# A decoder block on eight cores: first loads in another order, zeros multiplied at the start, additions ahead of rests, five more splits on GpSimd, the last chunk in halves

## The diff under test

At the start the loads come in another order (unit 0 front ahead of the small table; unit 1 front only after four tiles of x; unit 1 back after all of x for t = 0), ACT and DVE split in that order, and PE takes the four half units one after the other, four d each, for t = 0. Ahead of that it multiplies a zeroed piece of `kh` 16 times into a bank that nobody reads yet. The first `add_down` stand ahead of `gated_rest`, and the splits between them are spread differently. POOL takes the rests of the last four units of the output projection and of the first of the last stage; the slot `R_H + 1` comes two places earlier in `RAW_FIRST`. DVE's last two head rests go ahead of a unit, `residual(0)` too, and one unit moves to d = 4. From chunk 5 on fewer units are split ahead. The last chunk's gate and up are computed for one tile of 128 columns (gate and up side by side, 256) after the other, and turned and multiplied by `down` apart.

```diff
@@ -187,6 +187,8 @@
...
+WARM = 16
 HI, LO = block_hi_order(), block_lo_order()
@@ -227,7 +229,7 @@
...
-RAW_FIRST = [R_TMP, R_AHEAD, R_AHEAD + 1, R_H, RING[0], RING[1], R_H + 1, RING[2], RING[3]]
+RAW_FIRST = [R_TMP, R_AHEAD, R_AHEAD + 1, R_H, R_H + 1, RING[0], RING[1], RING[2], RING[3]]
 RAW_CYCLE = [R_TMP, R_H + 2, R_H + 3, R_AHEAD, R_H + 4, R_AHEAD + 1, R_H, RING[0], RING[1], R_H + 1, RING[2], RING[3]]
@@ -259,8 +261,9 @@
...
-BEFORE_SILU = [10, 13, 20, 28] + [min(6 * c + 11, 6 * CHUNKS) for c in range(4, CHUNKS)]
-BEFORE_TURN = [11, 18, 25, 32] + [min(6 * c + 14, 6 * CHUNKS) for c in range(4, CHUNKS)]
+BEFORE_SILU = [10, 13, 20, 28, 35, 39] + [min(6 * c + 7, 6 * CHUNKS) for c in range(6, CHUNKS)]
+BEFORE_TURN = [11, 18, 25, 32, 38, 42] + [min(6 * c + 10, 6 * CHUNKS) for c in range(6, CHUNKS)]
...
@@ -268,7 +271,7 @@
 def lo_by_pool(n):
-    return U_Q <= n < U_WO + 4
+    return U_Q <= n <= U_FFN2
@@ -459,6 +462,13 @@
...
             return (d + 4) % DT
+        def last_half(f, up):
+            return ps[:, 4 + f, P * up:P * (up + 1)]
+        def last_turned(f):
+            return ps[:, 2 + f, 0:P]
...
@@ -644,15 +654,20 @@
...
+            def load_end(n, end):
+                done = front_in[n] if end == 0 else raw_in[(LANE_GATE, LANE_UP)[n]]
+                sp.dma_start(br[:, UNIT_SLOT[n] + end, :], stream[n, :, (FRONT, BACK)[end]]).then_inc(done, 16)
+            load_end(0, 0)
             sp.dma_start(consts[:, :], smalls).then_inc(g_in, 16)
-            for n in range(2):
-                sp.dma_start(br[:, UNIT_SLOT[n], :], stream[n, :, FRONT]).then_inc(front_in[n], 16)
             for t in range(2):
...
                     if t == 0 and d == DT // 2:
-                        for n in range(2):
-                            sp.dma_start(br[:, UNIT_SLOT[n] + 1, :], stream[n, :, BACK]).then_inc(raw_in[(LANE_GATE, LANE_UP)[n]], 16)
+                        load_end(1, 0)
+                        load_end(0, 1)
                     sp.dma_start(h[:, d:d + 2, th(t)], xT[:, d:d + 2, th(t)]).then_inc(x_in[t][d // 2], 16)
+                if t == 0:
+                    load_end(1, 1)
                 if t == 0:
...
@@ -712,9 +727,8 @@
...
             lo_part(U_V)
-            for n in range(U_V + 1, U_FFN2):
-                if lo_by_pool(n):
-                    lo_part(n)
+            for n in range(U_V + 1, U_FFN2 + 1):
+                lo_part(n)
                 if n == U_WO + 3:
...
@@ -787,16 +801,19 @@
...
             nc.scalar.activation(eps_col[:, 1:2], eps_col[:, 0:1], ACT.Sqrt)
-            for n in range(2):
-                act.wait_ge(front_in[n], 16)
-                nc.scalar.activation(bh[:, UNIT_SLOT[n], :], br[:, UNIT_SLOT[n], :], ACT.Copy).then_inc(block_hi, 1)
+            def end_hi(n, end):
+                act.wait_ge(front_in[n] if end == 0 else raw_in[(LANE_GATE, LANE_UP)[n]], 16)
+                slot = UNIT_SLOT[n] + end
+                nc.scalar.activation(bh[:, slot, :], br[:, slot, :], ACT.Copy).then_inc(block_hi, 1)
+            end_hi(0, 0)
             act.wait_ge(g_in, 16)
...
                 if d == 4:
-                    for n in range(2):
-                        act.wait_ge(raw_in[(LANE_GATE, LANE_UP)[n]], 16)
-                        nc.scalar.activation(bh[:, UNIT_SLOT[n] + 1, :], br[:, UNIT_SLOT[n] + 1, :], ACT.Copy).then_inc(block_hi, 1)
+                    end_hi(1, 0)
+                    end_hi(0, 1)
                 norm_hi("ffn1", 0, d)
+            end_hi(1, 1)
             for d in range(DT):
...
@@ -1088,7 +1105,7 @@
...
-            for c in range(CHUNKS):
+            for c in range(CHUNKS - 1):
                 for n in units_before_silu(c):
...
@@ -1102,6 +1119,22 @@
...
+            act.wait_ge(f2["mul"], CHUNKS - 2)
+            for f in range(2):
+                act.wait_ge(f2["gu"], 4 * (CHUNKS - 1) + f + 1)
+                nc.scalar.activation(silu_out[:, f, :], last_half(f, 0), ACT.Silu, scale=sm[:, S_N3 + 4:S_N3 + 5]).then_inc(f2["silu"], 1)
+                if f == 0:
+                    for n in range(U_FFN2 + BEFORE_TURN[CHUNKS - 2], UNITS - 2):
+                        hi_part(n)
+                act.wait_ge(f2["turn"], CHUNKS + f)
+                if f == 0:
+                    act.wait_ge(f2["down"], 2 * (CHUNKS - 2))
+                nc.scalar.activation(qh[:, f, :], last_turned(f), ACT.Copy).then_inc(f2["hi"], 1)
+                if f == 0:
+                    hi_part(UNITS - 2)
+                    hi_part(UNITS - 1)
         @block.vector
...
@@ -1133,18 +1166,21 @@
...
             nc.vector.memset(ones[:, :], 1.0 / ATT).then_inc(const_ready, 1)
-            for n in range(2):
-                s = UNIT_SLOT[n]
-                dve.wait_ge(block_hi, HI["front", n])
+            nc.vector.memset(kh[:, 0, 0:512].bitcast(F32), 0.0).then_inc(const_ready, 1)
+            def end_lo(n, end):
+                s = UNIT_SLOT[n] + end
+                dve.wait_ge(block_hi, HI[("front", "back")[end], n])
                 nc.vector.tensor_tensor(bl[:, s, :], br[:, s, :], bh[:, s, :].bitcast(F32), ALU.subtract).then_inc(block_lo, 1)
+            end_lo(0, 0)
             dve.wait_ge(g_in, 16)
...
                 if d == 4:
-                    for n in range(2):
-                        s = UNIT_SLOT[n] + 1
-                        dve.wait_ge(block_hi, HI["back", n])
-                        nc.vector.tensor_tensor(bl[:, s, :], br[:, s, :], bh[:, s, :].bitcast(F32), ALU.subtract).then_inc(block_lo, 1)
+                    end_lo(1, 0)
+                    end_lo(0, 1)
                 norm_lo("ffn1", 0, d)
+            end_lo(1, 1)
             for d in range(DT):
...
@@ -1294,20 +1330,21 @@
...
             gate_product(2, 1)
-            gated_rest(2, 0)
-            gated_rest(2, 1)
             for q in range(16):
...
                 if q == 1:
+                    gated_rest(2, 0)
+                if q == 4:
                     key_lo(X_T1)
-                if q == 4:
+                if q == 8:
+                    gated_rest(2, 1)
+                if q == 9:
                     sums_lo(PLAIN, "s34")
-                if q == 7:
+                if q == 12:
                     key_lo(X_T3)
-                if q == 10:
+                if q == 14:
                     key_lo(X_T4)
-                if q == 12:
-                    a22_lo(PLAIN)
+            a22_lo(PLAIN)
...
@@ -1583,7 +1620,7 @@
...
-            for step, n in HEAD_STEPS:
+            for step, n in HEAD_STEPS[:-3] + HEAD_STEPS[-2:] + HEAD_STEPS[-3:-2]:
                 {"probs": probs_lo, "head": head_lo, "weights": lo_part}[step](n)
@@ -1593,13 +1630,13 @@
...
+            residual(0)
             lo_part(AFTER_HEADS)
-            residual(0)
-            lo_part(AFTER_HEADS + 1)
             for d in range(DT):
...
                 if d == 4:
+                    lo_part(AFTER_HEADS + 1)
                     lo_part(AFTER_HEADS + 2)
...
@@ -1631,6 +1668,20 @@
...
                 turned_lo(c)
+            dve.wait_ge(f2["turn"], CHUNKS - 2)
+            for f in range(2):
+                dve.wait_ge(f2["silu"], CHUNKS + f)
+                nc.vector.scalar_tensor_tensor(out=y[:, f, :], in0=last_half(f, 1), scalar=sm[:, S_N3 + 4:S_N3 + 5], in1=silu_out[:, f, :],
+                                               op0=ALU.mult, op1=ALU.mult).then_inc(f2["mul"], 1)
+                if f == 0:
+                    for n in range(U_FFN2 + BEFORE_TURN[CHUNKS - 2], UNITS - 2):
+                        lo_part(n)
+                if f == 1:
+                    lo_part(UNITS - 1)
+                dve.wait_ge(f2["hi"], CHUNKS + f)
+                nc.vector.tensor_tensor(ql[:, f, :], last_turned(f), qh[:, f, :].bitcast(F32), ALU.subtract).then_inc(f2["lo"], 1)
+                if f == 0:
+                    lo_part(UNITS - 2)
             for c in range(2):
...
@@ -1685,21 +1736,29 @@
...
-            pe.wait_ge(block_lo, LO["front", 1])
-            for t in range(2):
-                for d in range(DT):
-                    if t == 0 and d == DT // 2:
-                        pe.wait_ge(block_lo, LO["back", 1])
-                    pe.wait_ge(norms["ffn1"][f"lo{t}"], d + 1)
-                    for g in range(2):
-                        mm = plain(g, t, d)
-                        if d == DT - 1:
-                            mm.then_inc((g_done if g == 0 else u_done)[t], 1)
-                    if t == 1 and d == 3:
-                        pe.wait_ge(c_in, 32)
-                        norm_stats("ffn1", 0)
-                    if t == 1 and d == 5:
-                        norm_scales("ffn1", 0)
+            pe.wait_ge(const_ready, 3)
+            for _ in range(WARM):
+                nc.tensor.matmul(ps[:, 7, :], kh[:, 0, 0:P], kh[:, 0, 0:512], start=True, stop=True)
+            for end in range(2):
+                for g in range(2):
+                    pe.wait_ge(block_lo, LO[("front", "back")[end], g])
+                    for d in range(4 * end, 4 * end + 4):
```

(53 more changed lines are left out.)

## The computation

```python
h = h + 0.5 * _swiglu(_rms(h, ffn1_norm), ffn1_w_gate, ffn1_w_up, ffn1_w_down)
u = _rms(h, mix_norm) @ w_in                    # q, k, v, conv a, conv gate
attn = dilated causal attention of 8 heads (3 patterns, weighted by log-sum-exp)
conv = silu(layernorm(depthwise conv, width 31, of a * sigmoid(gate)))
h = h + concatenate([attn, conv]) @ w_out
h = h + 0.5 * _swiglu(_rms(h, ffn2_norm), ffn2_w_gate, ffn2_w_up, ffn2_w_down)
# _swiglu(x, g, u, d) = (silu(x @ g) * (x @ u)) @ d;  _rms: x * rsqrt(mean(x*x) + 1e-6) * gain
```

## Baseline

| what | value |
|---|---|
| median of 2 runs | 729.85 us (729.58 to 730.11) |
| profiled execution | 728.53 us, its span (core 1) 726.7 us |
| spans of the cores | 724.9 to 726.7 us |
| PE busy | 706.3 us (97%), 4175 matmuls |
| DVE / ACT / POOL busy | 610.7 / 337.8 / 50.3 us |
| first matmul of core 1 | 9.71 us |
| PE's share of the chain that ended last | 80%; DVE 10%, DMA 6% |

### Its profile

How to read it: one execution, slowest core, us unless ns; L and a number is a source line. 1 busy time by engine, 2 the same in 40 slices (tenths; PEclk the granted TensorE clock), 3 DMA queues, 4 the chain that set the end, 5 groups by cost and what they waited for, 6 DMA issues and landing times.

```text
span 726.7 us, 10993 instructions; the slowest of 8 cores (724.9 to 726.7 us)
## 1 busy us (share of the span) xinstructions
PE 706.3 (97%) x4175; PEld 667.4 (92%) x4175; DVE 610.7 (84%) x1060; ACT 337.8 (46%) x484; POOL 50.3 (7%) x32
## 2 busy tenths in 40 slices
PE   4999999999999999999999999999999999999987
PEld 4899999999999999999999999999888778788876
DVE  4989897979979797998979798889996569799883
ACT  5864333322333332323333233387523748888772
POOL 0020000000000000000000000004920500000000
PEclk9999999999999999999999999999999999999999
DMA  8432031232212232221222221327730327989991
GB/s 231 142 114 72 5 113 59 87 87 56 84 65 88 59 88 87 81 82 42 88 59 87 87 87 28 115 78 203 211 129 1 114 90 221 330 256 338 326 330 53
DMA packets 32468, 88.52 MB, mean 122 GB/s; under 512 B 3616, under 2 KB 5920, under 8 KB 32416
## 3 DMA queue, kind: packets, MB, share of 16 engines
q1 hardware_dynamic: 32272, 87.46, 38.4%
q10 hardware_dynamic: 144, 0.36, 0.1%
HBM read 87.28 MB, written 0.52 MB: 121 GB/s over the span
## 4 chain that ended last, share of the span: by engine, by line
PE 80%; DVE 10%; DMA 6%; issue 2%; ACT 1%; SPq 1%; ACTq 0%; DVEq 0%
PE ps L1643 26%; PE ps L1645 26%; PE ps L1644 26%; DMA h<-in_stream 4%; DVE wl L1111 3%; DVE xl L1111 1%; DMA h<-in_xT 1%; DVE acc L584 1%; PE ps L1928 1%; DVE xl L1130 1%; ACT wh L744 1%; PE ps L1956 1%; DVE h L1182 1%; DVE xraw L1201 0%; SPq L655 0%
## 5 line engine op out<-in xcount | busy, mean ns | idle before, releaser
L1643 PE MATMUL ps<-xoh,bh 128*128 128x352 f32 x604 | 196.6, 325 | 9.7 <-DVE xol L1130 9.7
L1645 PE MATMUL ps<-xoh,bl 128*128 128x352 f32 x604 | 195.1, 323 | 0.0
L1644 PE MATMUL ps<-xol,bh 128*128 128x352 f32 x604 | 194.8, 322 | 0.0
L1643 PEld LDWEIGHTS ps<-xoh,bh 128*128 128x128 f32 x604 | 114.3, 189 | 9.7 <-issue 9.7
L1643 PE MATMUL ps<-kh,bh 128*128 128x352 f32 x376 | 121.5, 323 | 1.6 <-DVE h L1182 1.3
L1644 PE MATMUL ps<-kl,bh 128*128 128x352 f32 x376 | 121.1, 322 | 0.0
L1645 PE MATMUL ps<-kh,bl 128*128 128x352 f32 x376 | 120.9, 321 | 0.0
L1644 PEld LDWEIGHTS ps<-xol,bh 128*128 128x128 f32 x604 | 114.5, 190 | 0.0
L1645 PEld LDWEIGHTS ps<-xoh,bl 128*128 128x128 f32 x604 | 114.4, 189 | 0.0
L1182 DVE SCALAR_TENSOR_TENSOR h<-ps,h 128x352 f32<-128x352 f32 x176 | 84.8, 519 | 15.9 <-PE ps L1645 15.9
L1643 PEld LDWEIGHTS ps<-kh,bh 128*128 128x128 f32 x376 | 70.6, 188 | 3.0 <-issue 1.9
(11 more groups left out here) (260 smaller groups left out, 1281.9 us busy)
## 6 DMA issues: line engine op xcount, KB each, us to landing
wraw<-in_stream SPq DMA_DIRECT2D x48, 512.0 KB, 6.1
br<-in_stream SPq DMA_DIRECT2D x69, 256.0 KB, 4.3
h<-in_stream SPq DMA_DIRECT2D x26, 512.0 KB, 11.1
br<-in_stream SPq DMA_DIRECT2D x24, 512.0 KB, 3.3
ahead<-in_stream SPq DMA_DIRECT2D x12, 512.0 KB, 10.3
a<-in_stream SPq DMA_DIRECT2D x19, 256.0 KB, 4.6
tmp<-in_stream SPq DMA_DIRECT2D x6, 512.0 KB, 9.1
h<-in_xT SPq DMA_DIRECT2D x8, 352.0 KB, 8.7
```

What stands on the lines that cost most here:

```text
L1643: nc.tensor.matmul(o, lhs_hi, rhs_hi, start=start, stop=False)
L1644: nc.tensor.matmul(o, lhs_hi, rhs_lo, start=False, stop=False)
L1645: return nc.tensor.matmul(o, lhs_lo, rhs_hi, start=False, stop=stop)
```

## Forecast, written ahead of the run

TensorE was taken as the bound, 706.3 of 726.7 us. Core 3, then slowest, sums 726.5 + 1.6 - 1.3 - 0.3 - 2.6 + 0.5 = 724.4, 2.3 below the old span: 727.5 against the median; range 725.0 to 729.9.

## Timing with the edit

The edit hardly moved the run time (-0.43%).

The changed kernel takes 726.87 us (median of 9 runs), the kernel before 729.83 (median of 8): a ratio of 0.9957, 95% interval 0.9946 to 0.9968. That is 3.0 us less by the medians and 3.1 by the ratio, and at 2% no change. The profiled execution of after took 726.63 us.

A forecast was written before the change was run, and what follows sets the result against it.

The forecast's parts named there:

- Rival 1: At the start: clock stays full through the longer wait, or statistics come with less; 726.0 us, chance 0.25.
- Start: Up to the first statistics matmul: its time stays, PE only waits longer, about 3 us; 0 before the clock.
- Clock: Behind the statistics wait: every core loses clock; 0 for core 1, which paid already, +1.6 us for core 3.
- a second slow stretch: Behind the statistics wait: upper bound of the clock loss, +1.6 us on each core.
- First additions: Near 67 us: additions ahead of the rests remove PE's waits for `h`; -1.4 us core 1, -1.3 core 3.
- Five units: From about 602 to 614 us: five splits moved from DVE to GpSimd cost nothing; `tmp` refill goes to 614.
- Heads: Near 622.95 us: head's rest no longer behind units 4 and 5, -0.8 us; residual ahead of unit 6, -0.2.
- Gain's rest: Near 629 us, at d = 4: a second DVE split makes a new PE wait of +0.7 us.
- `ql` waits: Last stage: shorter look-ahead removes both early PE waits for `ql`; -2.2 us core 1, -2.6 core 3.
- Last chunk: End of last stage: halves add +0.3 in matmuls, -0.2 in the chain, +0.4 in switches and output; +0.5 us.
- Rival 3: From 602 to 614 us: GpSimd splits block DVE's probability and head rests; 731 to 734.5 us, chance 0.05.

The follow-up runs named there:

- start_as_before: Changed kernel with the old order of first loads, copies, rests and matmuls and no zeros at the start: 724.92 us, ratio 0.9944 to the kernel before.
- z_adds_as_before: Changed kernel plus eight zero matmuls ahead of the first statistics matmul, with first additions behind the rests again: 723.5 us, +1.8 against the same without that reversal.
- z_ahead_as_before: Changed kernel plus eight zero matmuls before the first statistics matmul, with the last stage's old split look-ahead: 723.8 us, +2.1 against the same without that reversal.
- no_zeros: Changed kernel without its 16 matmuls of zeros at the start, new start order kept: 725.88 us, ratio 0.9958 to the kernel before.

## Looking back

### Why the prediction was right, and where it was not

The forecast of 727.5 us is 0.6 above what was measured, and its mechanism is the one that is seen: gains of several us in the program, given back in part by the clock behind a longer wait. Rival 1 (726.0) is nearly as near in the number, but its reason, a start that pays, is shown false by `start_as_before`. The nearness of the number is in part luck: the slowest core was forecast at 724.4 us and came at 724.5, but it is another core, and a clock term that was too small there is in part balanced by a last-chunk term that did not come and by gains in the program that were larger (core 3 gained 5.2 us where 3.7 were forecast without the clock). By its steps:

- **Start, 0.** Right. The statistics matmul stayed at 23.9 and 23.5 us. The wait grew to 1.65 to 2.9 us on seven cores, not to 3 on all; core 2 waited 0.54, as its clock had fallen earlier.
- **Clock, +1.6 on every core that hadn't paid.** The mechanism is right, the size is not. Four of eight cores in the profile paid two stretches, 2.7 us by the count on core 0. The prediction had this in its bounds ("a second slow stretch"). Cores 1 and 6 paid one stretch there and core 2 one near 11.5 us. And core 3, for which it was charged, did not pay; core 0 took its place as the slowest. Core 3 was forecast at 724.4 and came at 721.3; core 0 at 724.5 holds the time.
- **First additions, -1.4 and -1.3.** Right in place, and about -1.6 (the stage went from 558.1 to 556.4, and `z_adds_as_before` gives 1.6).
- **Five units, 0.** Right, and the refill of `tmp` went to 614.26 us where 614 was said. But so is more than was said: the change of owner could have been left out.
- **Heads, -0.8 and -0.2.** -0.63 together: the wait for the head's rest is gone, its restart of 0.15 did not come on top. The step that failed is the residual: its wait is 0.35, where it was 0.36. It went ahead of unit 6's split, but unit 5's, moved behind the heads, now stands in the same place ahead of it; the prediction counted the one move and not what the other put there.
- **Gain's rest, +0.7.** 0.41 and its restart, 0.55.
- **`ql` waits, -2.2 and -2.6.** Right: 2.1 in `z_ahead_as_before`, one wait left.
- **Last chunk, +0.5.** Missed: it came at 0. Gates and ups take 5.69 us whole (710.75 to 716.44, core 1 before) and 6.07 in halves (708.36 to 714.43, core 0 after): +0.4 with all switches in it, where the prediction had 0.3 and a part of its 0.4. From the last turn to the matmul behind it, it is 1.31 us whole (719.17 to 720.48) and 0.96 in halves (718.55 to 719.51): -0.35, where -0.2 was taken. From the first gate matmul to the end of DVE's last addition that makes 13.49 us before and 13.53 after. The rest of the guess of +0.4 has no counterpart in the trace. The stage agrees: core 1 went from 101.77 to 100.07 us, and -2.2 + 0.55 make -1.65.
- **Rival 3** did not happen: 0.94 to 0.96 us for the probabilities' rests, as before.

```profile
602.41 9.47 POOL L708 TENSOR_TENSOR wl<-wraw,wh 128x1024 fp32r<-128x1024 f32 x4 [10.96 <-ACT wh L758]
611.84 2.40 POOL L708 TENSOR_TENSOR kl<-tmp,kh 128x1024 fp32r<-128x1024 f32 x1
611.94 1.82 DVE L1612 TENSOR_TENSOR xl<-ps,xh 128x768 fp32r<-128x768 f32 x2 [0.29 <-ACT xh L1066]
613.68 1.63 DVE L1144 TENSOR_TENSOR wl<-ahead,wh 128x1024 fp32r<-128x1024 f32 x1
616.10 1.21 DVE L1144 TENSOR_TENSOR wl<-ahead,wh 128x1024 fp32r<-128x1024 f32 x1
```

Core 0, after. The DVE split that overlaps GpSimd's last one by 0.56 us (613.68 to 614.24) takes 1.63 us, the next one 1.21, and the two PSUM-reading rests beside GpSimd's split take 0.91 each. The prediction allowed 0.6 us for this contention; it was 0.4. It is what the Trainium skill says in "SBUF — State Buffer", section "Who interferes with whom": a VectorE instruction with two SBUF inputs contends with a GpSimd one that reads SBUF, one that takes an input from PSUM does not. The trace agrees, and the time didn't move by it, as the next waits on PE are not for that unit.

### What to carry to other kernels

When work ahead of a fixed event is made faster, the wait for that event grows, and on TensorE a longer wait can cost the clock of what follows: look at the windows behind it on all cores, and if the chain can't be shortened, multiply zeros in the wait, enough of them for an execution in which the inputs come late. Before giving an engine's work to another one, ask whether a new order in the same queue would remove the wait by itself. Compare cores at full clock, stage by stage, when the whole time is too coarse.

### What the runs showed of the hardware that was not expected

Whether the clock falls is not settled by the length of the wait alone: after 1.65 and 1.71 us it fell on core 6 of the changed kernel and core 4 of `start_as_before`, after 1.66 it held on core 3. Nor does a longer wait cost more: 2.52 us were followed by one slow stretch (core 1 of the changed kernel), 2.15 by two (core 5). The stretches behind the statistics come in two sizes, 3.4 and 6.8 us at half clock. It also fell once near 520 us, in a stage with 1.1 us of idle time and small matmuls (0.91 over 20 us, core 3 of `no_zeros`), 2.4 us on that stage, so the start is not the only place. And the landing of the last store moved by 1 us, from 2.1 to 3.1 us behind its issue, between programs whose last additions are alike, wherever one fetch of instructions fell behind that store.
